# Moving the weight tiles and the layer outputs of a float32r decoder kernel by multiples of 16 bytes in SBUF

## The chip, the cores and the metric

One core of one Trainium2 chip. The metric is device microseconds of one execution of the whole program.

## The reference

A decoder trunk of two layers on x of 512 tokens by 1024 channels in float32. Layer 0 mixes tokens with a Mamba-2 SSD mixer, layer 1 with differential attention; both have a gated MLP with a causal convolution of width 3. Every part stands between two RMS norms and is added to the residual stream.

```python
for i in range(DEPTH):                               # DEPTH = 2
    hn = rmsnorm(x, norm_mix_pre[i])
    m = mamba2_mixer(hn, ...) if i % 2 == 0 else diff_attention(hn, ...)
    x = x + rmsnorm(m, norm_mix_post[i])
    hn = rmsnorm(x, norm_ffn_pre[i])
    x = x + rmsnorm(conv_ffn(hn, ...), norm_ffn_post[i])
```

The large products are: mixer in 1024 x 6176 and out 2048 x 1024, attention in 1024 x 3072 and out 1024 x 1024, and per layer FFN up 1024 x 5632 and down 2816 x 1024.

## The kernel before

Everything is kept channel-major: a partition is a channel of a chunk of 128, and the free dimension is the 512 tokens. The residual x is 8 chunks of 512 tokens.

**Split products.** Each large product is made from float32r halves. A value v is split into a high part hi (v written as float32r) and a low part lo = v - hi. `product` (lines 463 to 470) then issues three matmuls per 128 x 128 tile of weights: weights hi with input hi (L468), weights hi with input lo (L469), weights lo with input hi (L470). Each has its own weight load (the profile's PEld rows), and each streams 512 tokens, or 256 in the halves at a phase's end. All three accumulate in one PSUM tile.

**Units.** Weights come in units: 128 x 1024 (8 tiles, 24 products) for products from 1024 channels or halves of 2048, and 128 x 1408 (11 tiles, 33 products) for FFN down. A unit is loaded by DMA from SyncE's queue into `raw` (two slots), ScalarE writes the high part into `w_hi` (L416), VectorE the low part into `w_lo` (L431), and TensorE multiplies. The slot of a unit is its running number modulo 2. The eight phases in order are MIX (49 units), SOUT (16), UP0 (44), DN0 (16), QKV (24), AOUT (8), UP1 (44) and DN1 (16). The last four units of SOUT and DN and the last two of AOUT are computed in halves of 256 tokens (`pair_pe`), so they have twice as many products.

**Inputs of the products.** MIX, UP and QKV read the pre-normed stream `hn_hi`, `hn_lo`; SOUT reads the gated mixer output `y_hi`, `y_lo`; DN reads the FFN's hidden rows `h_hi`, `h_lo`; AOUT reads the attention output `o_hi`, `o_lo`. The first four units of UP0, QKV and UP1 (`wide_start`) have weights of their own in `fx`, `fy` or `ax`, `ay`, and run in halves of 256 tokens; unit 2 of MIX and unit 6 of SOUT use `own_hi`, `own_lo`, and units 2 and 3 of AOUT use `ax`.

**Order.** Each engine's order is written out by hand, with semaphores between them. Nothing is scheduled by a planner.

**Places.** Buffers are allocated one behind the other from byte 1152 of a partition, or reuse the bytes of ones that are released. The place of a buffer, here and below, is its first byte on a partition modulo 128. A tile of weights is 512 bytes further than the one before, a chunk of inputs 2048 bytes, and the second half of the tokens 1024 bytes, so the place of a buffer is also that of every tile, chunk and half in it. The slots of `w_hi` and `w_lo` are 5632 = 44 x 128 bytes apart, so both slots have one place. The unnamed buffers lead_in, lead_out, gap and own_lead are only fillers. Places before: x, raw, cg, cu, sg, hb, btok and xdd at 0; ident at 32; w_hi, w_lo, hn, y, h, o, fx, fy, ax, ay, own, first_raw, ybuf and the attention tiles at 96. So in every float32r product of the trace weights and inputs are at the same place.

**Number of products.** Lines L468 to L470 are also those of the groups by tile names: the profile writes out<-moving,weights.

Of the kernel before, what the change touches and what calls it, by code (L numbers as in the profile page):

```python
# [17 lines left out]
F32 = mybir.dt.float32  # L18
F32R = mybir.dt.float32r
# [4 lines left out]
P = 128  # L24
S = 512
# [4 lines left out]
YC = DI // P  # L30
NG, HG, HD = 8, 4, 64
HS = NG * HG
SSM_T, FFN_T = 4, 3
NH, DH = 8, 64
DFF = 2816
FC = DFF // P
HU = FC // 2
UW = HU * P
EPS = 1e-6
LAMBDA_INIT = 0.8 - 0.6 * math.exp(-0.3 * 1)  # L40
MASKED = -1e30

# [61 lines left out]
def trunk(nc, x_in, w_mix, w_sout, w_up0, w_dn0, w_qkv, w_aout, w_up1, w_dn1, params, lam_in, out):  # L104
    ctx = ExitStack()
    with ctx:
# [4 lines left out]
        def sb(name, shape, dt=F32, scope=ctx):  # L111
            return scope.enter_context(nc.sbuf_tensor(name, shape, dt))

        def sem(name):
            return ctx.enter_context(nc.semaphore(name))

        x = sb("x", [P, KC, S])
        raw = sb("raw", [P, 2, UW])
        sb("lead_in", [P, 56])
        w_hi = sb("w_hi", [P, 2, UW], F32R)  # L120
        w_lo = sb("w_lo", [P, 2, UW], F32R)
        sb("lead_out", [P, 72])
        par = sb("par", [P, NPAR])
        lam_v = sb("lam_v", [P, 4 * DH])
# [27 lines left out]
            sq_all = sb("sq_all", [P, KC, S], scope=lap)  # L152
        with ExitStack() as ssm:
            with ExitStack() as lap:
                ybuf = sb("ybuf", [P, YC, S], scope=lap)
            y_lo = sb("y_lo", [P, YC, S], F32R, scope=ssm)
            with ExitStack() as lap:
                acs_bc = sb("acs_bc", [P, HG, S], scope=lap)
                sb("early_hi", [P, HG, S], scope=lap)
                xc = sb("xc", [P, 2, S], scope=lap)  # L160
                bT = sb("bT", [P, S], scope=lap)
                cT = sb("cT", [P, S], scope=lap)
                ug_s = sb("ug_s", [P, SSM_T - 1 + S], scope=lap)
                cv_s = sb("cv_s", [P, S], scope=lap)
                btok = sb("btok", [P, NB, P], scope=lap)
                xdd = sb("xdd", [P, NB, HG, HD], scope=lap)
            y_hi = sb("y_hi", [P, YC, S], F32R, scope=ssm)
            sb("gap", [P, 1024], scope=ssm)
            with ExitStack() as lap:
                d_v = sb("d_v", [HS, S], scope=lap)  # L170
                d_e = sb("d_e", [HS, S], scope=lap)
                d_z = sb("d_z", [HS, S], scope=lap)
                t_v, t_w, t_e, t_z, t_p = (sb(n, [P, NB * HS], scope=lap)
                                           for n in ("t_v", "t_w", "t_e", "t_z", "t_p"))
                d_acs = sb("d_acs", [HS, S], scope=lap)
                d_ea = sb("d_ea", [HS, 1], scope=lap)
                last_row = sb("last_row", [P, P], scope=lap)
            xdt = sb("xdt", [P, NB, HG, HD], scope=ssm)
            m_t = sb("m_t", [P, HG, S], scope=ssm)
            cs_t = sb("cs_t", [P, HG, S - P], scope=ssm)  # L180
            cbm = sb("cbm", [P, S], scope=ssm)
            prev = sb("prev", [P, NB - 1, HG, HD], scope=ssm)
            pdec = sb("pdec", [P, HG, HD], scope=ssm)
            yt = sb("yt", [P, 2, S], scope=ssm)
            zs = sb("zs", [P, 2, S], scope=ssm)
            tri = sb("tri", [P, P], scope=ssm)
            dt_tok = sb("dt_tok", [P, NB, HS], scope=ssm)
            nacs = sb("nacs", [P, NB, HS], scope=ssm)
            acs_tok = sb("acs_tok", [P, NB, HS], scope=ssm)
            wdec = sb("wdec", [P, NB, HS], scope=ssm)  # L190
            acs_g = sb("acs_g", [P, NB, HG], scope=ssm)
            ecs_bc = sb("ecs_bc", [P, HG, S], scope=ssm)
            sb("own_lead", [P, 112], scope=ssm)
            own_raw = sb("own_raw", [P, KC * P], scope=ssm)
            own_hi, own_lo = sb("own_hi", [P, KC * P], F32R, scope=ssm), sb("own_lo", [P, KC * P], F32R, scope=ssm)
        with ExitStack() as ffn:
            h_hi = sb("h_hi", [P, FC, S], F32R, scope=ffn)
            h_lo = sb("h_lo", [P, FC, S], F32R, scope=ffn)
            with ExitStack() as lap:
                ug_f = sb("ug_f", [P, FFN_T - 1 + S], scope=lap)  # L200
                cg = sb("cg", [P, S], scope=lap)
                cu = sb("cu", [P, S], scope=lap)
                sg = sb("sg", [P, S], scope=lap)
                hb = sb("hb", [P, S], scope=lap)
            fy_hi, fy_lo = sb("fy_hi", [P, 2, KC * P], F32R, scope=ffn), sb("fy_lo", [P, 2, KC * P], F32R, scope=ffn)
            fx_hi, fx_lo = sb("fx_hi", [P, 2, KC * P], F32R, scope=ffn), sb("fx_lo", [P, 2, KC * P], F32R, scope=ffn)
        with ExitStack() as att:
            o_hi = sb("o_hi", [P, NH, S], F32R, scope=att)
            o_lo = sb("o_lo", [P, NH, S], F32R, scope=att)
            qT = sb("qT", [P, 2, S], scope=att)  # L210
            kT = sb("kT", [P, 2, S], scope=att)
            vT = sb("vT", [P, 2, S], scope=att)
            vtok = sb("vtok", [P, 2, NB, P], scope=att)
            dist_i = sb("dist_i", [P, S], mybir.dt.int32, scope=att)
            dist = sb("dist", [P, S], scope=att)
            sc = sb("sc", [P, 2, 2, S], scope=att)
            pr = sb("pr", [P, 2, 2, S], scope=att)
            at = sb("at", [P, NB, S], scope=att)
            aT = sb("aT", [P, NB, S], scope=att)
            ob = sb("ob", [P, S], scope=att)  # L220
            on = sb("on", [P, S], scope=att)
            with ExitStack() as lap:
                osq = sb("osq", [P, S], scope=lap)
                nmx = sb("nmx", [P, 2, 2], scope=lap)
                den = sb("den", [P, 2, 2], scope=lap)
                cf = sb("cf", [P, 2, 2], scope=lap)
            ay_hi, ay_lo = sb("ay_hi", [P, 2, KC * P], F32R, scope=att), sb("ay_lo", [P, 2, KC * P], F32R, scope=att)
            ax_hi, ax_lo = sb("ax_hi", [P, 2, KC * P], F32R, scope=att), sb("ax_lo", [P, 2, KC * P], F32R, scope=att)
# [71 lines left out]
        norm_no, n = {}, 0  # L300
# [725 lines left out]
        def out_phase_dve(dve, ph, b, nxt=None, first=2):  # L1026

            dve.wait_ge(lo_made, ph.U0 + first)
            if first % 2:
                split_lo_dve(dve, ph, first)  # L1030
            with dve.Fori((first + 1) // 2, ph.units // 2 - 1) as i:
                split_lo_dve(dve, ph, 2 * i, 0)
                split_lo_dve(dve, ph, 2 * i + 1, 1)
            split_lo_dve(dve, ph, ph.units - 2)
            first_units(split_lo_dve, dve, ph, range(3))
            split_lo_dve(dve, ph, ph.units - 1)
            first_units(split_lo_dve, dve, ph, (3,))
            boundary_dve(dve, b, nxt)
# [695 lines left out]
        def att_dve(dve, h, b):  # L1734
# [50 lines left out]
            if isinstance(h, int) and h == 1:  # L1785
# [4 lines left out]
                dve.wait_ge(dve_done, ch.value())  # L1790
                ch(nc.vector.tensor_scalar(lam_s[:, 4:5], lam_s[:, 4:5], -LAMBDA_INIT, None, ALU.add))
                dve.wait_ge(dve_done, ch.value())
# [113 lines left out]
        def _(pool):  # L1906
            n = 0

            def const(ins):
                nonlocal n  # L1910
                ins.then_inc(consts, 1)
                n += 1
# [8 lines left out]
            const(nc.gpsimd.memset(ones[:], 1.0))  # L1921
            const(nc.gpsimd.memset(eps[:], EPS))
            for i, width in enumerate((D, DI // NG, 2 * DH)):
# [73 lines left out]
        def _(dve):  # L1997
# [12 lines left out]
            with dve.Fori(2, NG - 1) as g, ch.loop(g, 2, NG - 3, MIX_CHAIN):  # L2010
# [22 lines left out]
                                    ALU.add).then_inc(lam_dots, 1)  # L2033
            ch(nc.vector.tensor_scalar(gsub[:], par[:, SUBLN:SUBLN + 1], 1.0 - LAMBDA_INIT, None, ALU.mult))
            out_phase_dve(dve, DN0, 2, QKV, first=3)
# [129 lines left out]
```

## Time and profile before

| | |
|---|---|
| median of 2 runs | 1435.88 us (1435.57 to 1436.19) |
| profiled execution, its own time | 1436.27 us |
| its span, first to last instruction | 1434.5 us |
| TensorE busy | 1417.3 us, 99% |
| TensorE weight loads busy | 1192.6 us, 83% |
| VectorE busy | 1027.8 us, 72% |
| ScalarE busy | 621.3 us, 43% |
| mean granted clock of TensorE | 0.998 |

Matmuls are pipelined: a row's duration reaches into the next ones, so the pace of TensorE is the distance from one start to the next. The rows of the weight loads overlap with the products before them. The granted clock is a share of 2.4 GHz.

### The profile page before, as it was taken

What the parts mean: (1) busy time and instruction counts of PE and PEld (TensorE: products, weight loads), DVE (VectorE), ACT (ScalarE), POOL (GpSimd) and SP (SyncE); (2) the same over time, 40 slices, a digit from 0 to 9 for tenths busy, and PEclk for the clock granted to TensorE, in tenths of its full rate; (3) what the DMA queues carried; (4) which work ended last, traced back from release to release, by engine and by line L of the source; (5) the groups of instructions that cost most, each with busy time, mean ns of one, the idle gap of its engine ahead of it and who ended that gap; (6) DMA issues with size and microseconds to landing.
All of it is one profiled execution on the core that took longest, in us unless ns stands there. A gap on an engine that the chain in (4) does not pass through costs nothing.

```text
span 1434.5 us, 21763 instructions
## 1 busy us (share of the span) xinstructions
PE 1417.3 (99%) x7506; PEld 1192.6 (83%) x7506; DVE 1027.8 (72%) x1575; ACT 621.3 (43%) x1019; POOL 112.9 (8%) x85
## 2 busy tenths in 40 slices
PE   8999999999999999999999999999999999999997
PEld 6888888888889888888888977777798888888887
DVE  6998889899437888888623677778588888886123
ACT  6656555557334323323323446556563332323221
POOL 0000000000110000000011032321110000000111
PEclk9999999999999999999999999999999999999999
DMA  4433332432231232323233112121212222233331
GB/s 169 176 137 126 142 125 109 138 140 74 89 132 38 96 102 88 102 91 110 101 101 139 31 59 74 59 74 56 89 63 84 92 102 96 94 105 103 101 101 60
DMA packets 37445, 142.34 MB, mean 99 GB/s; under 512 B 4176, under 2 KB 6352, under 8 KB 35344
## 3 DMA queue, kind: packets, MB, share of 16 engines
q1 hardware_dynamic: 37392, 141.63, 28.8%
q8 instruction: 34, 0.56, 0.2%
q14 instruction: 19, 0.16, 0.0%
HBM read 139.38 MB, written 2.23 MB: 99 GB/s over the span
## 4 chain that ended last, share of the span: by engine, by line
PE 94%; DVE 3%; DMA 1%; ACT 1%; issue 1%; SPq 0%; POOL 0%; POOLq 0%; ACTq 0%
PE bank L468 20%; PE bank L470 20%; PE bank L469 20%; PE b_x L468 7%; PE b_x L470 7%; PE b_x L469 7%; PE b_norm L1647 1%; PE b_norm L489 1%; PE b_y L1080 1%; PE b_y L468 1%; PE b_y L470 1%; PE b_y L469 1%; PE b_cb L1607 1%; DVE hn_lo L823 1%; PE b_x L1092 1%; PE b_y L1597 1%
## 5 line engine op out<-in xcount | busy, mean ns | idle before, releaser
L416 ACT ACTIVATE w_hi<-raw 128x1024 fp32r<-128x1024 f32 (+1 forms) x201 | 222.9, 1109 | 406.3 <-PE bank L470 291.1
L431 DVE TENSOR_TENSOR w_lo<-raw,w_hi 128x1024 fp32r<-128x1024 f32 (+1 forms) x181 | 234.1, 1293 | 229.2 <-ACT w_hi L416 229.1
L468 PE MATMUL bank<-hn_hi,w_hi 128*128 128x512 f32 x848 | 335.9, 396 | 2.9 <-DVE hn_lo L804 1.6
L470 PE MATMUL bank<-hn_hi,w_lo 128*128 128x512 f32 x848 | 330.8, 390 | 0.0
L469 PE MATMUL bank<-hn_lo,w_hi 128*128 128x512 f32 x848 | 330.3, 389 | 0.0
L468 PEld LDWEIGHTS bank<-hn_hi,w_hi 128*128 128x128 f32 x848 | 159.3, 188 | 38.1 <-DVE w_lo L431 3.2
L470 PEld LDWEIGHTS bank<-hn_hi,w_lo 128*128 128x128 f32 x848 | 159.2, 188 | 33.9
L469 PEld LDWEIGHTS bank<-hn_lo,w_hi 128*128 128x128 f32 x848 | 159.4, 188 | 32.1
L468 PE MATMUL bank<-h_hi,w_hi 128*128 128x512 f32 (+1 forms) x352 | 127.9, 363 | 0.0
L470 PE MATMUL bank<-h_hi,w_lo 128*128 128x512 f32 (+1 forms) x352 | 127.6, 362 | 0.0
L469 PE MATMUL bank<-h_lo,w_hi 128*128 128x512 f32 (+1 forms) x352 | 127.6, 362 | 0.0
L468 PE MATMUL b_x<-hn_hi,w_hi 128*128 128x512 f32 x320 | 124.6, 389 | 0.0
L469 PE MATMUL b_x<-hn_lo,w_hi 128*128 128x512 f32 x320 | 124.5, 389 | 0.0
L470 PE MATMUL b_x<-hn_hi,w_lo 128*128 128x512 f32 x320 | 124.5, 389 | 0.0
L1064 DVE SCALAR_TENSOR_TENSOR cv_s<-ug_s,par,cv_s 128x512 f32<-128x512 f32 x96 | 72.0, 750 | 6.9 <-DVE cv_s L1064 0.9
L469 PEld LDWEIGHTS bank<-h_lo,w_hi 128*128 128x128 f32 x352 | 66.4, 189 | 10.3
L470 PEld LDWEIGHTS bank<-h_hi,w_lo 128*128 128x128 f32 x352 | 66.4, 189 | 10.3
L468 PEld LDWEIGHTS bank<-h_hi,w_hi 128*128 128x128 f32 x352 | 66.4, 189 | 10.3
L1498 ACT ACTIVATE sg<-cg 128x512 f32<-128x512 f32 x44 | 27.9, 633 | 104.3 <-DVE cg L1064 104.3
L468 PEld LDWEIGHTS b_x<-hn_hi,w_hi 128*128 128x128 f32 x320 | 60.1, 188 | 13.0 <-issue 0.6
L469 PEld LDWEIGHTS b_x<-hn_lo,w_hi 128*128 128x128 f32 x320 | 60.1, 188 | 12.5
L470 PEld LDWEIGHTS b_x<-hn_hi,w_lo 128*128 128x128 f32 x320 | 60.1, 188 | 12.5
(326 smaller groups left out, 2476.7 us busy)
## 6 DMA issues: line engine op xcount, KB each, us to landing
raw<-w_up SPq DMA_DIRECT2D x80, 512.0 KB, 3.2
raw<-w_mix SPq DMA_DIRECT2D x48, 512.0 KB, 3.3
raw<-w_dn SPq DMA_DIRECT2D x32, 704.0 KB, 4.1
raw<-w_qkv SPq DMA_DIRECT2D x20, 512.0 KB, 3.2
acs_bc<-scratch SPq DMA_DIRECT2D x8, 1024.0 KB, 5.7
ecs_bc<-scratch SPq DMA_DIRECT2D x8, 1024.0 KB, 4.7
raw<-w_sout SPq DMA_DIRECT2D x16, 512.0 KB, 3.2
first_raw<-w_up SPq DMA_DIRECT2D x8, 512.0 KB, 6.4
```

What stands on the lines that cost most here:

```text
L416: nc.scalar.activation(halves_of(ph, j if own else rep, own or first and j < 4)[0], raw_of(ph, rep, first and j < 4), ACT.Copy).then_inc(h ...
L431: nc.vector.tensor_tensor(lo, raw_of(ph, rep, first), hi.bitcast(F32), ALU.subtract).then_inc(lo_made, 1)
L468: nc.tensor.matmul(acc[:], wh, hi, start=first, stop=False)
L469: nc.tensor.matmul(acc[:], wh, lo, start=False, stop=False)
L470: return nc.tensor.matmul(acc[:], wl, hi, start=False, stop=last)
L489: last = nc.tensor.matmul(b_norm[:, b:b + 1], squares[:, b * P:(b + 1) * P], mean_col[:, mean:mean + 1], start=True, stop=True)
L823: nc.vector.scalar_tensor_tensor(hn_lo[:, m, tokens(t)], x[:, m, tokens(t)], gain(*GAINS[b][1], m), hn_hi[:, m, tokens(t)].bitcast(F32), A ...
L1064: ins = nc.vector.scalar_tensor_tensor(dst, ug[:, t:t + S], col(wcol + t), dst, ALU.mult, ALU.add)
L1080: last = nc.tensor.matmul(dst, xdt[:, c, hh, :], m_t[:, hh, c * P:(c + 1) * P], start=True, stop=c == 0)
L1092: last = nc.tensor.matmul(b_x[:, c // 2, (c % 2) * 2 * P:(c % 2) * 2 * P + 2 * P], btok[:, c, :], xdd[:, c, :, :].rearrange("p h d -> p (h ...
L1498: nc.scalar.activation(sg[:], cg[:], ACT.Silu).then_inc(gate_ready, 1)
L1597: last = nc.tensor.matmul(scores_in[i % 2][:, t, 0:keys], qT[DH * t:DH * t + DH, b1, i * P:(i + 1) * P], kT[DH * t:DH * t + DH, b1, 0:keys ...
```

## The change

`LINE` is 4 elements, 16 bytes. The weight buffers get a row of UW + 16 elements per slot, of which the view takes UW from element 4 on. The slots are then 5632 + 64 bytes apart. The buffers of y, h and o become flat rows with 32 elements (128 bytes) more, and the view begins 7, 6 or 5 times 16 bytes in. ybuf, which is released to y_lo, moves with it. The filler early_hi grows by 128 bytes, so that what is behind it stays clear of y_hi.

| buffer | place before | place after | weights behind it after (slot 0, slot 1) |
|---|---|---|---|
| w_hi, w_lo slot 0 | 96 | 112 | |
| w_hi, w_lo slot 1 | 96 | 48 | |
| hn_hi, hn_lo | 96 | 96 | 16, 80 |
| y_hi, y_lo, ybuf | 96 | 80 | 32, 96 |
| h_hi, h_lo | 96 | 64 | 48, 112 |
| o_hi, o_lo | 96 | 48 | 64, 0 |
| fx, fy, ax, ay, own | 96 | 96 | |

All other buffers move by multiples of 128 bytes, so they keep their places. The last byte used of a partition goes from 228,704 to 229,216. The instructions of each engine, their order and their waits are the same, with other addresses.

```diff
+LINE = 4
...
+        def rows(name, n, lead, dt=F32, scope=ctx):
+
+            return sb(name, [P, n * S + 8 * LINE], dt, scope)[:, lead * LINE:lead * LINE + n * S].rearrange(
+                "p (n s) -> p n s", n=n)
+
...
-        w_hi = sb("w_hi", [P, 2, UW], F32R)
-        w_lo = sb("w_lo", [P, 2, UW], F32R)
+        w_hi = sb("w_hi", [P, 2, UW + 4 * LINE], F32R)[:, :, LINE:LINE + UW]
+        w_lo = sb("w_lo", [P, 2, UW + 4 * LINE], F32R)[:, :, LINE:LINE + UW]
...
-                ybuf = sb("ybuf", [P, YC, S], scope=lap)
-            y_lo = sb("y_lo", [P, YC, S], F32R, scope=ssm)
+                ybuf = rows("ybuf", YC, 7, scope=lap)
+            y_lo = rows("y_lo", YC, 7, F32R, ssm)
...
-                sb("early_hi", [P, HG, S], scope=lap)
+                sb("early_hi", [P, HG * S + 8 * LINE], scope=lap)
...
-            y_hi = sb("y_hi", [P, YC, S], F32R, scope=ssm)
+            y_hi = rows("y_hi", YC, 7, F32R, ssm)
...
-            h_hi = sb("h_hi", [P, FC, S], F32R, scope=ffn)
-            h_lo = sb("h_lo", [P, FC, S], F32R, scope=ffn)
+            h_hi = rows("h_hi", FC, 6, F32R, ffn)
+            h_lo = rows("h_lo", FC, 6, F32R, ffn)
...
-            o_hi = sb("o_hi", [P, NH, S], F32R, scope=att)
-            o_lo = sb("o_lo", [P, NH, S], F32R, scope=att)
+            o_hi = rows("o_hi", NH, 5, F32R, att)
+            o_lo = rows("o_lo", NH, 5, F32R, att)
```

## Rows read from the trace of the kernel before

**Rows 1.** The page, its head and line 4 (the chain that ended last)

```profile
span 1434.5 us, 21763 instructions
...
PE 1417.3 (99%) x7506; PEld 1192.6 (83%) x7506; DVE 1027.8 (72%) x1575; ACT 621.3 (43%) x1019; POOL 112.9 (8%) x85
...
PE 94%; DVE 3%; DMA 1%; ACT 1%; issue 1%; SPq 0%; POOL 0%; POOLq 0%; ACTq 0%
```

**Rows 2.** Busy time by stretch: us, each engine busy (instructions), clock, DMA, GB/s

```profile
0.00:375.00 375.00, 368.45 (x2073) 308.43 (x2074) 325.98 (x486) 219.12 (x353) 6.92 (x25) 1.00 0.37 131
...
470.00:765.00 295.00, 295.00 (x1302) 244.05 (x1302) 207.69 (x272) 87.88 (x105) 8.13 (x4) 1.00 0.29 99
...
1080.00:1370.00 290.00, 290.00 (x1297) 240.67 (x1296) 207.08 (x272) 88.92 (x107) 8.13 (x4) 1.00 0.30 99
```

**Rows 3.** TensorE in order of time, FFN up stage: start us, us, what

```profile
499.92 0.39 PE L468 MATMUL b_x<-hn_hi,w_hi 128*128 128x512 f32 x1
...
505.36 0.39 PE L468 MATMUL b_x<-hn_hi,w_hi 128*128 128x512 f32 x1
```

**Rows 4.** The same, halves of 256 tokens, FFN down stage

```profile
779.79 0.28 PE L469 MATMUL b_x<-h_lo,w_hi 128*128 128x256 f32 x1
...
781.11 0.28 PE L468 MATMUL b_x<-h_hi,w_hi 128*128 128x256 f32 x1
```

**Rows 5.** Groups of TensorE by form: line, out<-moving,weights, shape xcount | busy us, mean ns

```profile
L468 PE MATMUL bank<-hn_hi,w_hi 128*128 128x512 f32 x848 | 335.9, 396 | 2.9 <-DVE hn_lo L804 1.6 <-DVE w_lo L431 1.0 <-issue 0.2
...
L468 PE MATMUL b_x<-hn_hi,w_hi 128*128 128x512 f32 x320 | 124.6, 389 | 0.0
...
L468 PE MATMUL bank<-h_hi,w_hi 128*128 128x512 f32 x264 | 102.7, 389 | 0.0
...
L468 PE MATMUL bank<-h_hi,w_hi 128*128 128x256 f32 x88 | 25.2, 287 | 0.0
L468 PE MATMUL bank<-y_hi,w_hi 128*128 128x512 f32 x64 | 25.2, 394 | 0.0
...
L1092 PE MATMUL b_x<-xdd,btok 128*128 128x256 f32 x48 | 11.8, 381 | 0.6 <-DVE xdd L1436 0.6
```

**Rows 6.** TensorE in order of time, mixer stage, float32 product with tiles xdd and btok

```profile
102.28 1.46 PE L1092 MATMUL b_x<-xdd,btok 128*128 128x256 f32 x6
103.39 0.58 PE L468 MATMUL bank<-hn_hi,w_hi 128*128 128x512 f32 x1
```

**Rows 7.** TensorE in order of time, mixer stage, behind the norm's small matmuls

```profile
170.84 0.49 PE L468 MATMUL bank<-hn_hi,w_hi 128*128 128x512 f32 x1
171.16 0.40 PE L469 MATMUL bank<-hn_lo,w_hi 128*128 128x512 f32 x1
171.40 0.40 PE L470 MATMUL bank<-hn_hi,w_lo 128*128 128x512 f32 x1
171.63 0.40 PE L468 MATMUL bank<-hn_hi,w_hi 128*128 128x512 f32 x1
171.87 0.39 PE L469 MATMUL bank<-hn_lo,w_hi 128*128 128x512 f32 x1
172.09 0.39 PE L470 MATMUL bank<-hn_hi,w_lo 128*128 128x512 f32 x1
...
173.25 0.39 PE L469 MATMUL bank<-hn_lo,w_hi 128*128 128x512 f32 x1
```

**Rows 8.** Groups of VectorE by form, the split's low parts

```profile
L431 DVE TENSOR_TENSOR w_lo<-raw,w_hi 128x1024 fp32r<-128x1024 f32 x149 | 182.0, 1222 | 85.1 <-ACT w_hi L416 85.1
...
L431 DVE TENSOR_TENSOR w_lo<-raw,w_hi 128x1408 fp32r<-128x1408 f32 x32 | 52.0, 1626 | 144.0 <-ACT w_hi L416 144.0
...
L431 DVE TENSOR_TENSOR ax_lo<-first_raw,ax_hi 128x1024 fp32r<-128x1024 f32 x2 | 2.4, 1220 | 0.0
```

## The prediction

> **What bounds the kernel now.** I read the page first: TensorE is busy 99% of the span, the waits of the chain that ended last fall to TensorE at 94%, and VectorE, the next engine, is busy 72% [rows 1]. Then the busy time by stretch: in the two stretches of FFN up and down products TensorE is busy for all of 295.00 and 290.00 us at full granted clock (1.00, the 2.4 GHz level), while VectorE works 207.69 of 295.00 us [rows 2]. No wait is left there to remove. What remains is how often TensorE starts a product, and that is read from the starts in order of time, since the durations overlap (a product shown with 0.39 us is followed by the next after 0.23).
>
> In the FFN up stage 24 starts lie between 499.92 and 505.36 us, so one product of 512 columns takes 5.44/24 = 226.7 ns [rows 3]. The columns alone take 512/2.4 = 213.3 ns. In the down stage halves of 256 columns start every 1.32/11 = 120.0 ns [rows 4]; the columns take 106.7. The surplus is 13.3 ns in both, so it belongs to the weight load, of which there is one per product, and not to the columns. 13.3 ns are 32 cycles of 2.4 GHz. A float32r tile of weights is 128 x 4 = 512 bytes on a partition, 32 pieces of 16 bytes. The change moves just these addresses by multiples of 16, so this surplus is what it can act on.
>
> **How many products it moves.** By the code, weights in w_hi and w_lo against hn: 48 mixer units, 80 FFN up units and 20 attention projection units of 24 products: 148 x 24 = 3,552, at 16 or 80 bytes behind the inputs instead of 0. The groups by form agree: bank x848 and b_x x320, each three times, is 3,504, and 48 go to b_y [rows 5]. Against h: 24 whole units of 33 products and 8 units in halves of 66: 1,320 (x264 and x88 are the groups' counts [rows 5]), at 48 and 112. Against y, with own_hi: 12 x 24 + 4 x 48 = 480, at 32 and 96 (one unit at 16). Against o: 6 x 24 + 2 x 48 = 240, at 64, 0 and 48. Together 5,592 products. Not moved: mixer unit 2 with 24 and the first four units of each wide phase, 576 halves, all with both operands at place 96.
>
> The whole surplus of the moved products is 5,592 x 13.3 ns = 74.5 us, 5.2% of the span. It is the most that can be won. There is no such ceiling on the other side.
>
> **The change part by part.** No instruction is added, removed or put in another order on any queue, and no wait is added. The 512 more bytes of a partition cost no time.
>
> *Weight places (slots 0 and 1 at 112 and 48, before both at 96).* The trace has no float32r product whose operands are at different places, so the cost is not shown, and I bound it from both sides. The lower end is the surplus gone: -13.3 ns a product, -74.5 us. The nearest row to that is the float32 product of xdd and btok, both at place 0: three products leave six recorded passes that begin in 102.28 + 1.46 - 0.38 (the length of the last, [rows 5]) = 103.36 us, so five steps of 1.08/5 = 216 ns for 256 columns at half the rate, 512 cycles [rows 6]. A weight load beside them costs 216 - 213.3 = 2.7 ns although both operands are at one place. So equal places alone do not make the 13.3 ns. The full-rate stream does, either because it leaves no room (then the address is nothing) or because half rate hides the meetings (then it may be something). The upper end comes from the mixer. Behind a break the starts are 171.16, 171.40, 171.63, 171.87, 172.09 and so on: steps of 240, 230, 240 and 220 ns by the rounded rows, and over nine steps to 173.25 us 2.09/9 = 232.2 ns [rows 7]. These have the same operands and places as the settled ones at 226.7, and no wait before them. So how the two streams meet does count, by some 5.5 ns on average and up to 240 - 226.7 = 13.3 in one step. An address shift of 16 bytes could stand for a time shift and make a product settle elsewhere. I take nothing (0 ns): the surplus is 13.3 ns for full and half products, in loops of very different pace, on every tile and both slots, which looks like a fixed toll of a load and not like an accident of phase; and the streams settle to it again after each disturbance. Ends kept for the range: -13.3 and +13.3 ns, with +5.5 as the likely size of a loss.
>
> The Trainium skill ("TensorE: Matmul & The Clock Gate", "Step-by-step: what each phase is for") says that TensorE reads moving operand and weights through two independent ports, so that loading the next weights takes no bandwidth from the running matmul. By that rule the places are free and the sum is 0, as I take it; but the row of 226.7 ns against 213.3 shows that a load is not free here, so I do not lean on it.
>
> *FFN rows, mixer and attention outputs (h at 64, y at 80, o at 48).* The same question and the same answer, 0, for 2,040 of the 5,592 products.
>
> *The reads and writes of VectorE and ScalarE.* The low parts of the weights take 1222 ns with raw at place 0, and 1220 ns with first_raw at place 96 and the same 1,024 columns [rows 8]: 96 bytes of shift move them by 0.2%. I cost them at 0. What hides them anyway is TensorE: VectorE has 295.00 - 207.69 = 87 us free in the up and down stretch [rows 2], so its work there could grow by 42% before it sets the pace. If that cover were gone, a unit would wait directly.
>
> Sum: 0 us. The profiled execution is 1436.27 us (span 1434.5 and 1.8 around it), 0.4 above the median of the runs, so I forecast the median, 1436 us, with a range of its own of 1433 to 1439.
>
> **The rivals.** *A: the streams settle worse (slower).* Place: every moved product. Price: each at the mean of the unsettled steps, +5.5 ns: 5,592 x 5.5 = 31 us, 1467 us. For it: the same addresses already give steps of 220 to 240 [rows 7], so the cost depends on how the streams meet, and the settled 226.7 is nearer to the low end of these steps. Against it: it settles in every stretch. Only the hn products at +5.5 would be 19.5 us, 1456. It passes 2% (28.7 us) from a mean of +5.1 ns; all at +9 ns, between the mean and the worst, would be 50 us, 1486.
>
> *B: equal places were the cause, and the surplus shrinks (faster).* All of it gone is 1436 - 74.5 = 1362 us; the price of the half-rate row, 2.7 ns instead of 13.3, is -10.6 x 5,592 = -59 us, 1377; only the low step of 220, -6.7 ns, is -37 us, 1399; and if just some of the pairs of places gain, say hn at one of two (1,776 x -10.6 = -19 us), 1417. For it: 32 pieces of 16 bytes and 32 cycles lost is what one collision per piece would give. Against it: the half-rate row has equal places and next to no toll, and two streams of one rate that collide once would be apart afterwards.
> The Trainium skill ("TensorE: Matmul & The Clock Gate", "Wait — 56ns, not 53.3ns?") gives about 2.5 ns over the columns between bf16 matmuls back to back, 215.7 for 512 columns. If the moved products came to that figure, an estimate is 5,592 x 10.9 = 61 us less, 1375. No row here shows a product at that pace.
>
> *C: the change does not reach what it moves.* The places follow from the allocation, and the views begin one or more pieces into a wider buffer, so the shift is real. What stays at 96, the 600 products, would read the same after; I give this no chance of its own, since its time is the forecast's.
>
> **How the numbers follow.** Forecast (no dependence on the place, or one that cancels) 0.55; A 0.27; B 0.18. Within A most of the weight lies from 1445 to 1486, so of its 0.27 I count 0.22 as over 2% and 0.05 within; of B's 0.18, 0.14 over 2% and 0.04 within. So faster 0.14, same 0.55 + 0.05 + 0.04 = 0.64, slower 0.22; 2% is about what a measurement of this kernel can tell from no change. The range leaves about 1 in 10 on each side: 1400 (the low step) to 1476 (between all at +5.5 and all at +9).
>
> **What would show it.** The starts in order of time in the FFN up stage. Forecast: 226.7 ns in units of both slots, 120.0 in the halves. A: units with steps of 229 to 240, perhaps in one slot only, alternating from unit to unit; TensorE stays at 99%, and VectorE's share falls. B: steps under 224, first seen in one of hn, h, y or o, as each has its own pair of places. The attention and mixer outputs are small (240 and 480 products), so the total is decided by hn and h. The prediction is wrong if the settled step of hn differs from 226.7 by more than 1 ns (5.6 us over all), or if the low parts of VectorE leave 1222 ns.

## The result and the profile after

The changed kernel takes 1458.93 us (1457.0 to 1460.87, two runs) against 1435.88: a ratio of 1.0161, 95% interval [1.0102, 1.0219]. It is slower by 23 us. The middle of its interval lies within 2%, its upper end just above.

The page of the changed kernel, with the rows that answer to [rows 1]:

```profile
span 1459.1 us, 21763 instructions
...
PE 1443.0 (99%) x7506; PEld 1195.6 (82%) x7506; DVE 1027.9 (70%) x1575; ACT 621.1 (43%) x1019; POOL 112.7 (8%) x85
...
PE 95%; DVE 3%; DMA 1%; ACT 1%; issue 1%; SPq 0%; POOL 0%; POOLq 0%; ACTq 0%
```

The instructions are as many as before. TensorE is as full as before (99%) and does the same work in 1443.0 instead of 1417.3 us: nothing waits more, the products take longer. The same by stretch (the up and down products, as in [rows 2]):

```profile
478.00:780.00 302.00, 302.00 (x1302) 244.71 (x1301) 207.97 (x272) 88.00 (x105) 8.18 (x4) 1.00 0.28 96
1100.00:1395.00 295.00, 295.00 (x1270) 238.21 (x1269) 206.19 (x270) 88.95 (x106) 8.18 (x4) 1.00 0.29 96
```

Both stretches are TensorE's alone, still at full granted clock (1.00), and VectorE does the same work with more room. Its low parts of the weights keep their time, against 1222 ns in [rows 8]:

```profile
L437 DVE TENSOR_TENSOR w_lo<-raw,w_hi 128x1024 fp32r<-128x1024 f32 x149 | 182.2, 1223 | 97.9 <-ACT w_hi L422 97.8
```

The starts in order of time show where the time went. First three starts of FFN up units, then three of FFN down units, then two of units in halves. Paces are worked out from starts in whole ns, which the lines show rounded to 10 ns:

```profile
670.72 0.40 PE L474 MATMUL b_x<-hn_hi,w_hi 128*128 128x512 f32 x1
...
676.32 0.40 PE L474 MATMUL bank<-hn_hi,w_hi 128*128 128x512 f32 x1
...
681.89 0.40 PE L474 MATMUL bank<-hn_hi,w_hi 128*128 128x512 f32 x1
...
698.66 0.40 PE L474 MATMUL bank<-h_hi,w_hi 128*128 128x512 f32 x1
...
706.22 0.40 PE L474 MATMUL bank<-h_hi,w_hi 128*128 128x512 f32 x1
...
713.91 0.40 PE L474 MATMUL bank<-h_hi,w_hi 128*128 128x512 f32 x1
...
790.14 0.28 PE L474 MATMUL b_x<-h_hi,w_hi 128*128 128x256 f32 x1
...
797.91 0.28 PE L474 MATMUL b_x<-h_hi,w_hi 128*128 128x256 f32 x1
```

A unit of 24 products takes 5.60 us in slot 0 (233.1 ns a product, weights at 112) and 5.57 us in slot 1 (232.5, weights at 48), where it took 5.44 (226.7, [rows 3]). A down unit of 33 products takes 7.56 us in slot 1 (229.0) and 7.69 in slot 0 (233.0). And 66 halves take 7.77 us, 117.7 ns each, where one took 120.0 [rows 4]. So full products became slower and halves faster. Over all starts at which one split product follows another without a break (some 4,650 steps of full products in each trace), the mean step is 232.5 ns against 227.2; for the halves of `pair_pe` it is 117.7 against 119.9 (797 steps). For the 4,776 full and 816 half products that were moved this gives 4,776 x 5.3 - 816 x 2.2 = 25.3 - 1.8 = 23.5 us.

Between the two spans lie 24.6 us, and not all of them come from the places. The first 20 us of the trace before and of this one:

```profile
0.00:20.00 20.00, 14.04 (x62) 11.54 (x63) 12.42 (x20) 13.42 (x20) 2.12 (x23) 1.00 0.69 252
...
0.00:20.00 20.00, 14.21 (x48) 11.32 (x49) 11.53 (x18) 13.41 (x20) 2.12 (x23) 0.83 0.71 252
```

The granted clock (the third number from the end) was 0.83 here against 1.00: from 10.6 to 17.3 us it was 0.50, the 1.2 GHz level, after a start in which TensorE had been busy for 5.1 of 10.5 us (5.5 before). Matched one by one (7,506 in each trace), the first 70 matmuls of TensorE take 3.2 us longer, the full products behind them 24.3 us longer, the halves 2.1 us less and the rest 0.9 us less. The other run of the changed kernel, with a mean granted clock of 0.998 as before, took 1457.0 us. So the places cost 21 to 22 us, and the rest of the 23 is the clock's. The 23.5 above is a little too much: it gives the mean step also to products behind a break.

The pace of a unit is not fixed by its addresses alone. The unit that starts at 670.72 us in layer 0 has this one as its twin in layer 1, with the same slot, places and tiles:

```profile
1297.00 0.40 PE L474 MATMUL b_x<-hn_hi,w_hi 128*128 128x512 f32 x1
...
1302.66 0.39 PE L474 MATMUL bank<-hn_hi,w_hi 128*128 128x512 f32 x1
```

It takes 5.66 us, 235.8 ns a product instead of 233.1. Nearly all units of slot 0 in this stage do.

### The profile page after: what moved, and what is told of

It is laid out like the page before. It is cut to its first block, busy times and chain, and to the rows that moved or that the text cites. A ratio compares the mean times of both kernels' runs of the same rounds, so it can differ in the third digit from the quotient of the medians.

```text
span 1459.1 us, 21763 instructions
## 1 busy us (share of the span) xinstructions
PE 1443.0 (99%) x7506; PEld 1195.6 (82%) x7506; DVE 1027.9 (70%) x1575; ACT 621.1 (43%) x1019; POOL 112.7 (8%) x85
## 4 chain that ended last, share of the span: by engine, by line
PE 95%; DVE 3%; DMA 1%; ACT 1%; issue 1%; SPq 0%; POOL 0%; POOLq 0%; ACTq 0%
PE bank L474 21%; PE bank L475 20%; PE bank L476 20%; PE b_x L474 7%; PE b_x L475 7%; PE b_x L476 7%; PE b_norm L1653 1%; PE b_norm L495 1%; PE b_y L1086 1%; PE b_y L474 1%; PE b_y L475 1%; PE b_y L476 1%; PE b_cb L1613 1%; DVE hn_lo L829 1%; PE b_x L1098 1%; PE b_y L1603 1%
## 5 line engine op out<-in xcount | busy, mean ns | idle before, releaser
L437 DVE TENSOR_TENSOR w_lo<-raw,w_hi 128x1024 fp32r<-128x1024 f32 (+1 forms) x181 | 234.2, 1294 | 245.5 <-ACT w_hi L422 245.4
L474 PE MATMUL bank<-hn_hi,w_hi 128*128 128x512 f32 x848 | 341.6, 403 | 2.7 <-DVE hn_lo L810 2.1
L475 PE MATMUL bank<-hn_lo,w_hi 128*128 128x512 f32 x848 | 336.0, 396 | 0.0
L476 PE MATMUL bank<-hn_hi,w_lo 128*128 128x512 f32 x848 | 335.3, 395 | 0.0
```

The source lines that it names most:

```text
L437: nc.vector.tensor_tensor(lo, raw_of(ph, rep, first), hi.bitcast(F32), ALU.subtract).then_inc(lo_made, 1)
L474: nc.tensor.matmul(acc[:], wh, hi, start=first, stop=False)
L475: nc.tensor.matmul(acc[:], wh, lo, start=False, stop=False)
L476: return nc.tensor.matmul(acc[:], wl, hi, start=False, stop=last)
```

## The experiments

The paces below are mean steps between the starts in each run's trace, full products and halves of `pair_pe`; ratios are against the kernel before on the same chip. The places in this section are modulo 128 until the period of 256 bytes is found below.

| run | what is placed how | us | ratio, 95% interval | full, ns | halves, ns |
|---|---|---|---|---|---|
| e1_weights | weights moved, rows not | 1460.62 | 1.0174 [1.0157, 1.0191] | 232.9 | 118.4 |
| e2_rows | rows moved, weights not | 1443.18 | 1.0055 [1.0038, 1.0072] | 228.8 | 118.2 |
| e3_shift | everything 32 bytes on | 1436.78 | 1.0008 [0.9999, 1.0018] | 227.2 | 119.9 |
| e7_halves64 | halves 64 bytes apart, slots 5760 apart | 1445.05 | 1.0062 [1.0048, 1.0075] | 230.2 | 115.6 |
| e8_lo128 | w_lo 128 bytes on | 1454.96 | 1.0126 [1.0111, 1.0142] | 231.2 | 119.1 |
| e9_exact16 | w_hi and w_lo both 16 and 80 behind | 1454.71 | 1.0130 [1.0114, 1.0145] | 231.5 | 118.5 |
| e10_halves256 | halves 64 apart, slots 5888 apart | 1433.11 | 0.9976 [0.9967, 0.9985] | 227.2 | 117.4 |
| e12_halves_apart | halves 64 (hi) and 192 (lo) apart | 1430.59 | 0.9957 [0.9944, 0.9971] | 227.2 | 113.9 |

**Which part costs: e1_weights and e2_rows.** The edits of e1:

```diff
-        w_hi = sb("w_hi", [P, 2, UW], F32R)
-        w_lo = sb("w_lo", [P, 2, UW], F32R)
+        w_hi = sb("w_hi", [P, 2, UW + 4 * LINE], F32R)[:, :, LINE:LINE + UW]
+        w_lo = sb("w_lo", [P, 2, UW + 4 * LINE], F32R)[:, :, LINE:LINE + UW]
```

> Only the weights are moved (slots at places 112 and 48); hn, h, y and o stay at 96, so all of them see 16 and 80. Theory R (what counts is the place of the weights relative to the moving rows; only equal places let the products settle at 226.7 ns): hn products 233.1 and 232.5 ns as in the changed kernel, h products no longer 233.0 and 229.0 but also 233.1 and 232.5, halves of 256 at 117 to 118 instead of 120; total 1436 + 3552 x 6.1 ns + 1224 x 6.1 ns - 816 x 2.4 ns = 1463 us at most, since the first products of a run are slow anyway: 1459 to 1463. Theory A (the absolute place of the moving rows of h, y, o costs time by itself): below the changed kernel, 1455 us.

e2 is the changed kernel with these two lines as before.

> Only the rows of y, h and o are moved (80, 64, 48); the weights stay at 96 in both slots. Theory R: hn products back to 226.7 ns; h products (weights 32 behind) in both slots alike at 229 to 233, y at 16 behind and o at 48 behind as well; halves below 120. Total 1436 + 1224 x 5 ns - 816 x 2.4 ns = 1440 us, range 1437 to 1442. Theory A: hn back too, h as in the changed kernel with one slot at 233 and one at 229. Theory S (what costs is that the two slots no longer lie a multiple of 128 bytes apart): everything at 226.7 and 120.0, 1436 us.

Starts of two units of e1 in slots 0 and 1:

```profile
601.92 0.40 PE L469 MATMUL b_x<-hn_hi,w_hi 128*128 128x512 f32 x1
...
607.58 0.39 PE L469 MATMUL bank<-hn_hi,w_hi 128*128 128x512 f32 x1
...
613.15 0.40 PE L469 MATMUL bank<-hn_hi,w_hi 128*128 128x512 f32 x1
```

They take 5.66 us (235.8 ns) and 5.57 (232.3). The slot 0 pace is higher than the changed kernel's 233.1 in this stage, although the operands of hn have the same places in both; that fitted neither theory and is taken up below. In e2 the hn units are back at 5.44 us:

```profile
605.43 0.39 PE L474 MATMUL bank<-hn_hi,w_hi 128*128 128x512 f32 x1
...
610.87 0.39 PE L474 MATMUL b_x<-hn_hi,w_hi 128*128 128x512 f32 x1
```

The down units of e2 take 233.3 ns in both slots, where the changed kernel has 229.0 and 233.0 with the same h. So the place of the weights against what streams past them is what counts, and theory S (the slots) and the absolute one fall for e1 and e2. The rows alone cost 7 us (1437 to 1442 was expected, 1443 came). The parts do not add up: 24 and 7 us alone, 23 together.

**Relative or absolute: e3_shift.**

```diff
+        sb("shift", [P, 8])
         x = sb("x", [P, KC, S])
```

> The kernel before with 32 bytes put ahead of everything: weights and inputs all at place 0 instead of 96, raw and x at 32. Theory R: nothing changes, 226.7 and 120.0 ns, 1436 us within 1. Theory A (place 96 is a good one by itself): 1455 to 1465 us, with products at 229 to 233 ns.

1436.78 us and 227.2 ns: a common shift of 32 bytes costs nothing that can be told from no change. Theory R held here.

**The price by itself: e4_bench.** A kernel of its own runs only the three products per tile, on eight tiles in turn, with places chosen by offsets (in elements) into the same buffers. One setting is two lines, 24 products to settle and 48 to measure:

```python
for k in range(24, 72):
    last = mm(bank[0][:, 0:512], W(k, 24, 24), M(k, 24, 24, 512), start=k % 24 == 0, stop=k % 24 == 23)
```

> This kernel leaves out the whole computation: it copies x to its output and times 46 settings of the product loop one after the other, each 72 matmuls (24 to settle, 48 to measure) in the order of the kernel (weights hi with input hi, hi with lo, lo with hi), nothing else running. Theory R: weights and moving rows at one place 226.7 ns whatever the place (0, 16, 64, 96); weights 16 to 112 bytes behind 229 to 234 ns; halves 120.0 at equal places and 116 to 119 otherwise; an offset of 4, 8 or 12 bytes lies with one of these. Theory M (a load meets the rows that stream while it runs, which are those of the product before it): with w_lo and m_lo both moved by the same 16 or 64 bytes, the pace stays 226.7, and with w_lo alone moved it is lost. Theory T (a fixed toll of 32 cycles per load at equal places): 496 columns take 528 cycles, 220.0 ns, 384 take 416 cycles, 173.3 ns. Rival of T (the start is locked to the period of 128 bytes, 32 columns): 496 and 480 columns do not settle at columns + 32 but at a multiple of 32 cycles, 226.7 and 213.3.

Settled paces, the mean of the last 24 steps: weights 0 bytes behind 226.7 ns, 16: 226.7, 32: 233.3, 48: 233.3, 64: 233.3, 80: 232.1, 96: 234.2, 112: 233.3; 4, 8 and 12 bytes: 232.3, 230.8, 233.3. With both operands at place 0, 64 or 96 it is 226.7; at place 16 it is 230.0, where theory R said 226.7. Only w_lo 16 bytes behind: 232.2; only w_hi: 228.9. Halves at 0 to 112 bytes: 120.0, 118.3, 118.3, 117.8, 113.3, 119.0, 118.8, 120.0. A loop of w_hi with m_hi alone, one product per tile, has 226.7 at equal places and 233.3 with the weights 64 bytes behind, so this is not peculiar to split products. No other engine works beside the loop, so their reads are not needed for any of this. Theory M fell: w_lo and m_lo moved together by 16 or 64 bytes gave 232.2 and 231.1, not 226.7. Theory T fell as well. Equal places with 448 and 496 columns, and 496 columns with the weights 16 bytes behind (24 products between the two starts of a pair):

```profile
572.70 0.37 PE L214 MATMUL bank<-m_hi,w_hi 128*128 128x448 f32 x1
...
577.66 0.37 PE L214 MATMUL bank<-m_hi,w_hi 128*128 128x448 f32 x1
...
603.59 0.39 PE L222 MATMUL bank<-m_hi,w_hi 128*128 128x496 f32 x1
...
608.95 0.39 PE L222 MATMUL bank<-m_hi,w_hi 128*128 128x496 f32 x1
...
652.38 0.38 PE L234 MATMUL bank<-m_hi,w_hi 128*128 128x496 f32 x1
...
657.65 0.38 PE L234 MATMUL bank<-m_hi,w_hi 128*128 128x496 f32 x1
```

These are 206.7, 223.3 and 220.0 ns: 48, 40 and 32 cycles over the columns. So 32 cycles are no fixed toll of a load, but what one rhythm leaves. 384 columns gave 173.3 (32 cycles), 480 gave 216.7 (40), so the rival, multiples of 32 cycles alone, fell too.

**One place, two paces: e5_entries.** 16 bytes behind gave 226.7 here and 233 in the kernel. The bench was run with each setting entered in four ways.

> Leaves out the whole computation; the product loop of the bench again, with weights 0 to 112 bytes behind the moving rows, each setting entered in four ways: behind 4 or 7 small matmuls, behind products with weights 80 bytes behind, and behind products at equal places. It asks why 16 bytes behind settled at 226.7 ns in the bench and at 233 in the kernel. Theory P (several stable rhythms, and the entry chooses): at 16 bytes behind 226.7 when entered from equal places, 230 to 233.3 from one of the other entries; at equal places 226.7 from every entry. Rival (the bench lacks something of the kernel, such as the reads of the other engines): 16 bytes behind gives 226.7 from every entry. Halves of 256: 120.0 at equal places and 113.3 at 64 bytes behind from every entry.

At 16 bytes behind the pace was 233.3 behind 4 or 7 small matmuls and behind products with weights 80 bytes behind, and 226.7 behind products at equal places. At equal places (0) it was 226.7 from every entry. 32 bytes and more had one pace each within 0.2 ns. Halves at 64 bytes behind gave 113.3 from one entry and 117.8 from two, where 113.3 was expected from all. Theory P held: some placements have more than one stable rhythm, and what ran before chooses. The kernels show the same. In e1 nearly all units of slot 0 take 235.5 ns in the up stage of layer 0 and 233.2 in that of layer 1, in the changed kernel 233.2 and 235.5, with hn and the weights at the same places in all four. What in the history makes the choice is not known: behind the same 4 small matmuls, halves at 64 bytes took 117.8 ns here and 113.3 in e11.

**Is there anything better for full products: e6_scan.**

> Leaves out the whole computation; a scan of 128 settings of 512 columns with the places of w_hi and w_lo chosen apart (0 to 112 bytes behind the moving m_hi) and m_lo at 0 or 64 bytes. If equal places are the best there is (theory R), none comes under 226.7 ns and nearly all lie at 229 to 234. The rival: as the halves fall from 120.0 to 113.3 ns at 64 bytes, some setting of full products falls to 220.0 ns (528 cycles), which would be worth 4,900 x 6.7 ns = 33 us in the kernel.

None of the 128 settings came under 226.7 ns. That pace was met at equal places and at one other setting, w_hi 0 and w_lo 16 bytes behind (m_lo at 0 in both), which e4 had at 232.2: two rhythms again. The rest lay from 228.9 to 236.7, with a mean of 232.3 over all. Each setting was entered in one way only, so a faster rhythm from another entry is not excluded.

**Using the halves: e7_halves64.** Only weights of products in halves are put 64 bytes behind. The core of the edit (the loops that split the last units are written out, so that their number is known):

```diff
-        w_hi = sb("w_hi", [P, 2, UW], F32R)
-        w_lo = sb("w_lo", [P, 2, UW], F32R)
+        w_hi = sb("w_hi", [P, 2, UW + 32], F32R)
+        w_lo = sb("w_lo", [P, 2, UW + 32], F32R)
...
+        def in_pairs(ph, j):
+            return ph.kind == "out" and isinstance(j, int) and j >= ph.units - (2 if ph is AOUT else 4)
...
-            slot = slot_of(ph, j)
-            return w_hi[:, slot, 0:ph.width], w_lo[:, slot, 0:ph.width]
+            slot, lead = slot_of(ph, j), APART if in_pairs(ph, j) else 0
+            return w_hi[:, slot, lead:lead + ph.width], w_lo[:, slot, lead:lead + ph.width]
```

> The kernel before with all full products left at equal places, and only the weights of the products in halves of 256 tokens put 64 bytes behind their inputs (the first four units of the wide phases, the last units of the out phases), as the bench found 113.3 ns there instead of 120.0. Theory R with the bench's price: 1,392 halves x 6.7 ns = 9.3 us, 1427 us, ratio 0.9935; in the trace 113.3 ns in the halves and 226.7 elsewhere. The rival (in the kernel the halves do not settle there, since chunks and accumulators change between them and the run has breaks): 117 to 119 ns as in the changed kernel, 1432 to 1434 us, ratio 0.998.

It was slower, 1445.05 us, which neither theory had. The halves did gain (115.6 ns in `pair_pe` and 114.7 in the wide starts), but full products, whose places modulo 128 were as before, lost. Starts of an up unit in slot 1, of one in slot 0, and of the next unit:

```profile
679.06 0.40 PE L475 MATMUL b_x<-hn_hi,w_hi 128*128 128x512 f32 x1
...
684.65 0.39 PE L475 MATMUL b_x<-hn_hi,w_hi 128*128 128x512 f32 x1
...
690.10 0.40 PE L475 MATMUL bank<-h_hi,w_hi 128*128 128x512 f32 x1
```

Slot 1 takes 5.59 us (232.9 ns), slot 0 5.45 (227.4). With 32 elements of filler a slot is 5632 + 128 bytes: its tiles have the same place modulo 128, but another modulo 256. So half of the halves stood 192 and not 64 bytes behind.

**The period is 256 bytes: e8_lo128, e11_bench256.** In e8 modulo 128 nothing moves:

```diff
         w_hi = sb("w_hi", [P, 2, UW], F32R)
+        sb("between", [P, 32])
         w_lo = sb("w_lo", [P, 2, UW], F32R)
-        sb("lead_out", [P, 72])
+        sb("lead_out", [P, 104])
```

> The kernel before with one filler of 128 bytes between w_hi and w_lo (and 128 behind, so that all later buffers move by 256). Modulo 128 every place is as before; modulo 256 w_lo is at 224 and all else at 96. In the run with halves 64 bytes apart the products of slot 1, whose tiles lay 128 bytes further modulo 256, took 232.9 ns and those of slot 0 settled at 226.7. Theory 256 (the period is 256 bytes): nearly all products of w lose the settled pace, 229 to 233 ns, 4,728 full products x 4.4 ns = 21 us, 1450 to 1460 us. Theory 128 (only modulo 128 counts, and slot 1 lost it for another reason): 1436 us, 226.7 ns. If 256 holds, the change under study moved w_lo and the low or high half of y, h and o by 128 bytes without saying so, and part of its cost is this.

1454.96 us. The up units take 5.54 us, 231.1 ns:

```profile
623.48 0.39 PE L469 MATMUL b_x<-hn_hi,w_hi 128*128 128x512 f32 x1
...
629.02 0.39 PE L469 MATMUL bank<-hn_hi,w_hi 128*128 128x512 f32 x1
```

> Leaves out the whole computation; the product loop of the bench with weights 0 to 240 bytes behind in steps of 16, and 256, 384, 512 and 1024; with w_hi or w_lo alone moved by 128 to 240; with m_lo moved; and halves at 0 to 240. Theory 256: 226.7 ns at 0, 256, 512 and 1024 bytes, 229 to 235 at 128 and 384; w_lo alone at 128 behind off the settled pace. Theory 128: 226.7 at 128 and 384 as well. Halves: 113.3 at 64 and perhaps at another distance such as 192; 120.0 at 0.

Pairs of starts 24 products apart: 16 bytes behind from a break and from equal places, 128 bytes, 256 bytes, and halves at 64 bytes.

```profile
66.13 0.40 PE L80 MATMUL bank<-m_hi,w_hi 128*128 128x512 f32 x1
...
71.73 0.40 PE L80 MATMUL bank<-m_hi,w_hi 128*128 128x512 f32 x1
...
88.23 0.39 PE L86 MATMUL bank<-m_hi,w_hi 128*128 128x512 f32 x1
...
93.67 0.39 PE L86 MATMUL bank<-m_hi,w_hi 128*128 128x512 f32 x1
...
342.04 0.39 PE L164 MATMUL bank<-m_hi,w_hi 128*128 128x512 f32 x1
...
347.61 0.40 PE L164 MATMUL bank<-m_hi,w_hi 128*128 128x512 f32 x1
...
655.19 0.39 PE L260 MATMUL bank<-m_hi,w_hi 128*128 128x512 f32 x1
...
660.63 0.39 PE L260 MATMUL bank<-m_hi,w_hi 128*128 128x512 f32 x1
...
1114.70 0.28 PE L434 MATMUL bank<-m_hi,w_hi 128*128 128x256 f32 x1
...
1117.42 0.28 PE L434 MATMUL bank<-m_hi,w_hi 128*128 128x256 f32 x1
```

They give 233.3, 226.7, 232.1, 226.7 and 113.3 ns. Settled, over the last 24 steps: 0, 256, 512 and 1024 bytes 226.7; 128 and 384 bytes 232.7. Theory 256 held. w_lo alone at 128 bytes gives 231.1, the pace of e8. m_lo alone at 128 gives 233.3, at 256 bytes 226.7. Equal places are not the only good ones: w_lo alone at 144 or 240 bytes behind gave 226.7 from a break too. With all weights moved alike, only 16, 144 and 240 bytes showed two paces, 226.7 when entered from equal places and 228.3 to 233.3 from a break.

**What the 16 bytes cost without the 128: e9_exact16.** In the changed kernel w_lo and one half each of y, h and o (y_hi, h_lo, o_lo) stand 128 bytes further modulo 256 than the other half, because each widened buffer grew by 128 bytes. e9 is e1 with a filler that puts w_lo right, as in e8.

> The change's weights alone (slots 16 and 80 bytes behind), but with a filler that brings w_lo back to its place modulo 256, so that high and low weights stand alike. If the 16 bytes themselves cost: the bench gives 233.3 ns at 16 behind when entered from a break or from 80 behind, and 232.0 at 80, so 4,728 x 6 ns = 28 us less 816 x 2 ns, 1460 to 1464 us, as with the weights moved alone before. If the silent 128 bytes were the cause: close to 1436 us.

1454.71 us, 6 us less than e1. That is below the 1460 to 1464 expected if the 16 bytes cost, and far above the 1436 if only the 128 did: both cost. Starts of four up units, slots 0, 1, 0, 1:

```profile
621.82 0.40 PE L470 MATMUL b_x<-hn_hi,w_hi 128*128 128x512 f32 x1
...
627.42 0.39 PE L470 MATMUL bank<-hn_hi,w_hi 128*128 128x512 f32 x1
...
632.99 0.39 PE L470 MATMUL bank<-hn_hi,w_hi 128*128 128x512 f32 x1
...
638.44 0.39 PE L470 MATMUL b_x<-hn_hi,w_hi 128*128 128x512 f32 x1
```

5.60 us (233.3 ns), 5.57 (232.1), 5.45 (227.1), 5.57: slot 0, 16 bytes behind, changes between the two rhythms that the bench has there, and slot 1 is at 80 bytes' 232.

**The better version: e10_halves256 and e12_halves_apart.** e10 is e7 with slots of UW + 64 elements.

> The run with halves 64 bytes apart once more, with the slots a multiple of 256 bytes apart (fillers of 256 instead of 128 bytes in a slot, 1024 bytes taken out of an unused gap). Theory 256: full products 226.7 ns in both slots; halves 113.3 where they settle and 115 to 118 in the first products, 1,392 x 4 to 6.7 ns = 5.6 to 9.3 us less than before: 1426.5 to 1430 us, ratio 0.9935 to 0.996. Theory 128: 1445 us again.

Full products are back at 227.2 ns, and the kernel is faster than before, 1433.11 us. The forecast of 1426.5 to 1430 missed: the halves of the down phase took the slower of the two rhythms. 66 of them lie between these starts, 7.77 us or 117.7 ns each:

```profile
781.01 0.28 PE L475 MATMUL b_x<-h_hi,w_hi 128*128 128x256 f32 x1
...
788.78 0.28 PE L475 MATMUL b_x<-h_hi,w_hi 128*128 128x256 f32 x1
```

In e12 the low weights of the halves stand another 128 bytes further (against e10; first in the wide starts, then in the slots):

```diff
-                return hi[:, j % 2, APART:APART + KC * P], lo[:, j % 2, APART:APART + KC * P]
+                return hi[:, j % 2, APART:APART + KC * P], lo[:, j % 2, APART + LO:APART + LO + KC * P]
...
-            slot, lead = slot_of(ph, j), APART if in_pairs(ph, j) else 0
-            return w_hi[:, slot, lead:lead + ph.width], w_lo[:, slot, lead:lead + ph.width]
+            slot, lead, lead_lo = slot_of(ph, j), *((APART, APART + LO) if in_pairs(ph, j) else (0, 0))
+            return w_hi[:, slot, lead:lead + ph.width], w_lo[:, slot, lead_lo:lead_lo + ph.width]
```

> The run with halves 64 bytes apart and slots a multiple of 256 apart, with w_lo of the halves another 128 bytes further (w_hi 64, w_lo 192 bytes behind). In the run before it the halves settled at 117.8 ns, the slower of the two rhythms that the bench found at 64 bytes (113.3 and 117.8, by entry); at 64 and 192 the bench shows 113.3 behind 4 small matmuls. If this pair settles at 113.3 also behind full products: 816 x 4.4 ns = 3.6 us and some of the 576 of the wide starts less, 1428 to 1430 us, ratio 0.9945 to 0.996. The rival (it has a slower rhythm too, and the full products lead into it): 1432 to 1434 us, ratio 0.998, with 116 to 119 ns in the halves.

```profile
781.27 0.28 PE L476 MATMUL b_x<-h_hi,w_hi 128*128 128x256 f32 x1
...
788.75 0.28 PE L476 MATMUL b_x<-h_hi,w_hi 128*128 128x256 f32 x1
```

7.48 us for 66 halves, 113.3 ns. The kernel takes 1430.59 us, 0.9957 [0.9944, 0.9971]: the fastest version here, by 5.5 us over the kernel before, and just above the 1428 to 1430 us expected. That this pair would keep to 113.3 in the kernel was partly luck: e11 has 113.3 behind 4 small matmuls for e10's pair as well, so the bench had not told the two apart.

## Why the prediction was right and wrong

The measured time lies in the range (1400 to 1476), and a change within 2% was the likeliest of the three. The forecast of no change did not come true: the kernel is slower by more than its runs scatter, and what happened is rival A.

- **What bounds the kernel** held. TensorE's rhythm alone sets the up and down stretches, no wait grew, and what the places cost is the step between products times their number (24.3 us for the full ones, less 2.1 for the halves). The other 3 us between the profiled runs are a stretch at the lower clock, which is no part of the change (the profiled run of e8 has one too, those of e1 and e9 have none).
- **The price of 0 ns for the weight places** is the step that failed. I took the 13.3 ns over the columns for a fixed toll of a load, because it was the same for 512 and 256 columns and in every stretch. The bench shows 32, 40 or 48 cycles at equal places, depending on the number of columns, and with other places 16 (halves at 64 bytes, e4) to 56 (236.7 ns, e6). The stretches agreed because all of them had the same places modulo 256, so their agreement was no evidence on this question.
- **The bound from the unsettled steps** (232.2 ns, +5.5) had the right size: the moved full products came to 232.5, +5.3. That it came so near is partly luck, since the row shows products at equal places before they settle, and the cost is a settled pace at other places, which in the benches lies anywhere from 226.7 to 236.7. What it did not carry over is the sign for the halves. I priced all 5,592 products alike, 31 us; the 816 halves gained 2.2 ns each, and the sum is 23.5.
- **The rule of two independent ports** (the Trainium skill, "TensorE: Matmul & The Clock Gate", "Step-by-step: what each phase is for") has the next weights load without taking bandwidth from the running matmul, by which the places would be free. For float32r they are not: one filler of 128 bytes ahead of the low weights costs 18 us (e8), and the measurement decides. Whether the two reads meet at a port is not shown. The prediction took the 0 and doubted the rule in the same paragraph; the doubt was right.
- **The argument from the half-rate row** was right in one thing: equal places are not what costs. Nothing faster was found for 512 columns, and B fell for full products. For halves B is true in small: 120.0 at equal places is among the highest of the bench, and 113.3 is there to be had.
- **That all other buffers keep their places** holds modulo 128 only, and the prediction counted in the same period. Of each pair of buffers that the change moved, one went 128 bytes further than named (w_lo, y_hi, h_lo, o_lo); with that taken out for the weights, the weights' shift costs 18 instead of 24 us (e9 against e1). Each of the two, alone, loses most of what both together lose.
- **VectorE and ScalarE** were priced right, at nothing: 1223 ns against 1222.

What stays open is what arbitrates. Many settled paces are multiples of 16 cycles (528, 544, 560 cycles for steps of 220.0, 226.7, 233.3 ns; 272 and 288 for halves), others lie between. The places count modulo 256 for weights against inputs, both at place 16 or 48 costs (230.0 to 233.3 ns, e4 and e5) where both at 0, 32, 64 or 96 does not, and some placements have two rhythms. Which accesses meet was not shown: pairing a load with the product that streams beside it (theory M) did not predict the paces.

## What to carry to other kernels

Where products run back to back on float32r, read the step between their starts over several hundred of them and compare it with the columns; a settled step that changes from slot to slot points to addresses. For 512 columns give every weight tile and every input, in both slots and in high and low parts alike, the same byte modulo 256 (a multiple of 32). For 256 columns that was not the best placement here. After any edit of a buffer's size ahead of them look at the places modulo 256 again, since 128 bytes of filler cost 1.3% here. Measure such a thing in a bench with breaks and entries like the kernel's, and then in the kernel, for the same placement can have two paces.

## What the runs showed of the hardware that was not expected

- With 512 columns of float32r the step settles at 226.7 ns at equal places modulo 256, and mostly at 229 to 234 ns elsewhere; of 128 placements with w_hi, w_lo and m_lo chosen apart, each entered once, none was faster.
- With 256 columns the order is turned: 120.0 ns at equal places, 113.3 with the weights 64 bytes behind.
- One placement can hold two paces for as long as it was watched (226.7 and 233.3 at 16 bytes, 113.3 and 117.8 at 64 bytes in halves, 233.2 and 235.5 in slot 0 of the changed kernel), chosen by what ran before.
- A float32 product in passes at half the rate, with both operands at place 0, took 216 ns for 256 columns, 2.7 over the columns ([rows 6]). No run moved its operands apart.
